# Three reorderings in a two-layer encoder trunk: two query pairs, a query pair's weights in spare tiles, and an early second FFN gate

## The chip, the cores and the metric

The kernel runs on one core of one Trainium2 chip. The metric is the device time of one execution in microseconds (us). A TensorE matmul instruction, a ScalarE (ACT) activation, a VectorE (DVE) or GpSimd (POOL) operation and a DMA issued by SyncE (SP) each run on their own engine, in that engine's program order, and wait for each other by semaphores that count up.

## The reference, cut to what matters

The program is an encoder trunk of two layers over 512 tokens of width 1024, in float32. Layer 0 mixes tokens by windowed attention with grouped queries, layer 1 by latent attention, and each is followed by a SwiGLU feed-forward network (FFN) of width 2816:

```python
h = x
for i in range(2):
    hn = rmsnorm(h, norm_mix[i])
    h = h + (windowed_gqa if i == 0 else mla)(hn, ...)     # 16 heads of 64, 4 key heads, |t - s| <= 128
    hn = rmsnorm(h, norm_ffn[i])
    g, u = split(hn @ w_gu[i])                             # 1024 -> 2 x 2816
    h = h + (silu(g) * u) @ w_down[i]
return rmsnorm(h, final_norm)
```

The kernel keeps full precision by splitting every factor of a product into a rounded high part and a remainder, x = hi + lo, and by taking three matmuls, hi·lo, lo·hi and hi·hi, for each product.

## The kernel before, in words

**Weights.** Weight blocks (1024 x 128, 512 KB) stream through two slots. SP loads a block into `w_raw[s]`, POOL (in a few places ACT) rounds it into `w_hi[s]`, VectorE subtracts for `w_lo[s]`, and TensorE uses both. The semaphores `w_in`, `w_hi_ready`, `w_ready` and `w_used` count these four steps over all blocks in one order. A split into `w_hi[s]` waits until TensorE has used the block that was in the slot before; a load into `w_raw[s]` waits until the remainder of the block that was in it is taken (`w_ready`). The helpers are `load` (L413 on SP, L346 is its wait), `w_split_hi` (POOL, L502) and `w_split_lo` (DVE, L2068); `product` (L1318, L1321, L1322) is the three matmuls.

**The first layer's attention.** TensorE's order is written out by hand. The first two query blocks (heads 0 to 3) have tiles and banks of their own and are multiplied before the values. Then comes `a_v(0)` (values of the first 128 tokens), `a_scores(0, 0)` and `a_scores(0, 1)` (scores of the first block of group 0, L1463), and `a_v(1)` to `a_v(3)`. From then on the 16 attention blocks b (4 groups of heads, 4 blocks of queries each) overlap: scores of b, transposes of b - 1 (`a_turn`, L1479), values of b - 2 (`a_values`, L1494 and L1495), and between them, as filler, the products of the later query blocks (`a_q_step(m, k)`, two for each later group). The first filler product, m = 2, is the third query block in all and the first block of the second group's pair (the pair number `C_Q // 2`); it waits for `w_ready` to reach `C_Q + 1` and for `a_v_lo(2)`.

The other engines follow written lists as well. VectorE takes a query block out of its bank with `a_q_out(m)` (L2205, into one half of `q_tmp`), ACT rounds it with `a_q_hi(m)` (L911), and VectorE subtracts in `a_q_lo(m)` (L2212); `q_ready` counts the remainders, and the scores of half i of group 0 wait for `i + 1` of them. For each attention block VectorE takes maxima (`a_max`, L2227), ACT exponentials (`a_exp`, L929), VectorE reciprocals (`a_invert`, L2236), and POOL normalises four heads (`a_normalise`, L576), for which `a_turn` waits. In the first block POOL did the two splits of the pair `C_Q // 2` after the four normalisings; VectorE took both remainders after `a_v_lo(3)` (L2218).

**The FFN.** Each layer's FFN runs in two halves of 11 hidden blocks. For block j TensorE makes the gate product (slot 0) and the up product (slot 1). VectorE multiplies the gate by the norm's factor `rs_t` into `gate_t` (L2378), ACT takes Silu into `gate_s` (L1041), POOL multiplies `gate_s` by `rs_t` (L663), VectorE multiplies the up product by it into `hid` (L2389), ACT rounds `hid` into `f_hi` (L1044), and VectorE subtracts into `f_lo` (L2391). `proj_free` counts the gates and `hid`s in their order; the product number u waits for all but the last of those before it. In the first half of a layer the four products of blocks 0 and 1 start before the norm is known (`part`): those of block 0 lie in banks 0 and 1, those of block 1 in banks 6 and 7, and from block 2 on a loop alternates banks 6 and 7 (`project`, which waits for `w_ready` and `proj_free`). VectorE's function `hidden` (in its `ffn_half`) does one block:

```python
wait(dve, w_used, 2 * c2 + 2 * j + 1)
...
dve.tensor_tensor(gate_t[:], banks[0 if first else 6][:], rs_t[:], ALU.mult).then_inc(proj_free, 1)
if first:
    w_split_lo(c2 + j + 2, 0, cols)
else:
    w_split_lo(c2 + j + 1, 1, cols)
...
dve.tensor_tensor(hid[:], banks[1 if first else 7][:], gate_s[:], ALU.mult).then_inc(proj_free, 1)
```

Of the kernel before, what the change touches and what calls it, by code (L numbers as in the profile page):

```python
# [22 lines left out]
F32 = mybir.dt.float32  # L23
F32R = mybir.dt.float32r
# [5 lines left out]
P = 128  # L30
# [104 lines left out]
def build(nc, x, positions, norm_mix, norm_ffn, a_w_qkv, a_sink, a_w_o, b_w_in, b_g_q, b_g_kv,  # L135
          b_w_uq, b_w_ukv, b_w_o, ffn_w_gu, ffn_w_down, final_norm, out):
    ctx = ExitStack()
    with ctx:
# [13 lines left out]
        def region(start, specs):  # L152

            tiles, at = [], start
            for name, shape, dtype in specs:
# [38 lines left out]

        (x_sq,) = region(scratch + 4 * 1024, [("x_sq", [P, NT, D], F32)])

        (q_tmp, aq_hi, aq_lo, ks_hi, ks_lo, kx_hi, kx_lo, s_a, apt_hi, apt_lo, av, oa_tmp, oa_sum) = \
            region(scratch, [
                ("q_tmp", [P, 2, T], F32), ("aq_hi", [P, 2, 2, T], F32R), ("aq_lo", [P, 2, 2, T], F32R),
                ("ks_hi", [P, 2, T], F32R), ("ks_lo", [P, 2, T], F32R),  # L200
                ("kx_hi", [P, 2, T], F32R), ("kx_lo", [P, 2, T], F32R),
                ("s_a", [P, 2, HG, SA], F32),
                ("apt_hi", [P, 2, 3, T], F32R), ("apt_lo", [P, 2, 3, T], F32R),
                ("av", [P, NT, GROUPS, 2 * HD], F32R), ("oa_tmp", [P, 2 * P], F32), ("oa_sum", [P, 2 * P], F32)])
        near = [tile_at(f"near{qb}", [P, 3 * P], F32, scratch + scratch_size + qb * 4 * SLOT + 4 * W_COLS)[0]
                for qb in range(NT)]

# [134 lines left out]
        def wait(eng, s, value):  # L342

            eng.wait_ge(s, value)
            if not isinstance(value, int):
                eng.nop(nofuse=True)  # L346
# [5 lines left out]
        def f(ap):  # L352
            return ap.bitcast(F32)
# [142 lines left out]
        def _(pool):  # L496
            def w_split_hi(c2, s, cols, kv=False):

                wait(pool, w_in[s], 16 * c2 + 16)
                if not (isinstance(c2, int) and c2 == 0):  # L500
                    wait(pool, w_used, 2 * c2 + s - 1)
                pool.tensor_scalar(split_part(w_hi, s, cols, kv), raw_part(s, cols, kv), 1.0, 1.0, ALU.mult, ALU.mult) \  # L502
                    .then_inc(w_hi_ready, 1)
# [66 lines left out]
            def a_normalise(b, hd):  # L570

                u = 4 * b + hd
                if hd % 2 == 0:
                    pool.wait_ge(rsum_ready, u + 2)
                view = s_a[:, b % 2, hd, 1:1 + a_keys(b)[1] * P]
                pool.tensor_scalar(view, view, stat[:, 2, u % 8:u % 8 + 1], 1.0, ALU.mult, ALU.mult).then_inc(p_ready, 1)  # L576
# [13 lines left out]
            for b in range(A_BLOCKS):  # L590
                g, n = divmod(b, NT)
                if n == 0:
                    if b >= 3:
                        a_o_split(b - 3)
                    a_normalise(b, 0)
                    a_normalise(b, 1)
                    a_normalise(b, 2)
                    a_normalise(b, 3)
                    if b + 2 < A_BLOCKS:
                        a_sink_column(b + 2)  # L600
                    if g:
                        a_w_lo(C_Q // 2 + g, 1)
                elif n == 1:
                    a_normalise(b, 0)
                    a_normalise(b, 1)
                    a_normalise(b, 2)
                    a_normalise(b, 3)
                    if b >= 3:
                        a_o_split(b - 3)
                    if b + 2 < A_BLOCKS:  # L610
                        a_sink_column(b + 2)
                elif n == 2:
                    a_normalise(b, 0)
                    a_normalise(b, 1)
                    a_normalise(b, 2)
                    a_normalise(b, 3)
                    if b >= 3:
                        a_o_split(b - 3)
                    if g < GROUPS - 1:
                        a_w_lo(C_Q // 2 + g + 1, 0)  # L620
                    if b + 2 < A_BLOCKS:
                        a_sink_column(b + 2)
                else:
                    a_normalise(b, 0)
                    a_normalise(b, 1)
                    a_normalise(b, 2)
                    a_normalise(b, 3)
                    if b + 2 < A_BLOCKS:
                        a_sink_column(b + 2)
                    if b >= 3:  # L630
                        a_o_split(b - 3)
                if b == 0:
                    w_split_hi(C_Q // 2, 0, W_COLS)
                    w_split_hi(C_Q // 2, 1, W_COLS)
            a_o_split(A_BLOCKS - 3)
            a_o_split(A_BLOCKS - 2)
# [190 lines left out]
        def _(act):  # L827
# [207 lines left out]
            def ffn_half(layer, half, n):  # L1035
                u0 = (U_FFN0, U_FFN1)[layer] + half * C_HALF
                j0 = (2 * layer + half) * HALF
                with act.Fori(0, HALF) as j:

                    wait(act, proj_free, u0 + 2 * j + 1)  # L1040
                    act.activation(gate_s[:], gate_t[:], ACT.Silu).then_inc(silu_ready, 1)  # L1041

                    wait(act, proj_free, u0 + 2 * j + 2)
                    act.activation(f_hi[:, j, :], hid[:], ACT.Copy).then_inc(f_hi_ready, 1)  # L1044
                if n is not None:
                    with act.Fori(0, KD // 2 - (n.gain is None)) as i:
                        for s in range(2):
                            split_x(n, 2 * i + s, s, h_fin[:, s, :] if n.gain is None else None)
# [266 lines left out]
        def _(pe):  # L1315
            def product(o, lh, ll, rh, rl, start, stop, mark=False):

                first = pe.matmul(o, ll, rh, start=start, stop=False)  # L1318
                if mark:
                    first.then_inc(w_used, 1)  # L1320
                pe.matmul(o, lh, rl, start=False, stop=False)  # L1321
                return pe.matmul(o, lh, rh, start=False, stop=stop)  # L1322

            def w_block(s, cols, k):

                return w_hi[s][:, k * cols:(k + 1) * cols], w_lo[s][:, k * cols:(k + 1) * cols]
# [172 lines left out]
            def a_q_step(m, k):  # L1499

                c = C_Q + m - 2
                if k == 0:
                    pe.wait_ge(w_ready, c + 1)
                    if m == 2:
                        pe.wait_ge(v_ready, 3)
                    else:
                        pe.wait_ge(q_tmp_ready, m)
                wh, wl = w_block(m % 2, P, k)
                last = product(banks[6][:], wh, wl, x_hi[:, k, :], x_lo[:, k, :], k == 0, k == KD - 1)
                if k == KD - 1:  # L1510
                    last.then_inc(w_used, 1)
# [552 lines left out]
        def _(dve):  # L2064
# [133 lines left out]
            def a_q_out(m):  # L2198

                if m < 2:  # L2200
                    dve.wait_ge(q01_used, m + 1)
                else:
                    dve.wait_ge(w_used, C_Q + m - 1)
                    dve.wait_ge(q_ready, m - 1)
                dve.scalar_tensor_tensor(q_tmp[:, m % 2, :], banks[3 + m if m < 2 else 6][:], q_gain[:, m:m + 1], rs_t[:],  # L2205
                                         ALU.mult, ALU.mult).then_inc(q_tmp_ready, 1)
# [53 lines left out]
            ot_lo_q = ot_lo[:].rearrange("p (g a) (n q) -> p g a n q", a=2, n=NT)  # L2260
            ot_hi_q = ot_hi[:].rearrange("p (g a) (n q) -> p g a n q", a=2, n=NT)
            a_q_out(0)
            a_q_lo(0)
            a_q_out(1)
            a_q_lo(1)
            dve.wait_ge(near_p, 3 * NT)
            a_v_lo(0)
# [4 lines left out]
            a_invert(0, 0)  # L2272
            a_v_lo(1)
            a_invert(0, 1)
            a_v_lo(2)
            a_v_lo(3)
            w_split_lo(C_Q // 2, 0, W_COLS)
            w_split_lo(C_Q // 2, 1, W_COLS)
            for b in range(1, A_BLOCKS):
                g, n = divmod(b, NT)  # L2280
# [81 lines left out]
            def ffn_half(layer, half, n, next_cols, mid=None):  # L2362
# [3 lines left out]
                def hidden(j, cols, first=False, second=False):  # L2366
                    if not second:
                        w_split_lo(c2 + j + 1, 0, cols)
                    if first:

                        invert_n(norms[2 * layer + 1])
                        w_split_lo(c2 + j + 1, 1, cols)
                        take_rs_t(norms[2 * layer + 1])

                    wait(dve, w_used, 2 * c2 + 2 * j + 1)
                    if not (isinstance(j, int) and j0 + j == 0):
                        wait(dve, silu_ready, j0 + j)
                    dve.tensor_tensor(gate_t[:], banks[0 if first else 6][:], rs_t[:], ALU.mult).then_inc(proj_free, 1)  # L2378
                    if first:

                        w_split_lo(c2 + j + 2, 0, cols)
                    else:
                        w_split_lo(c2 + j + 1, 1, cols)

                    wait(dve, w_used, 2 * c2 + 2 * j + 2)
                    wait(dve, silu_rs_ready, j0 + j + 1)
                    if not (isinstance(j, int) and j0 + j == 0):
                        wait(dve, f_ready, j0 + j)
                    dve.tensor_tensor(hid[:], banks[1 if first else 7][:], gate_s[:], ALU.mult).then_inc(proj_free, 1)  # L2389
                    wait(dve, f_hi_ready, j0 + j + 1)  # L2390
                    dve.tensor_tensor(f_lo[:, j, :], hid[:], f(f_hi[:, j, :]), ALU.subtract).then_inc(f_ready, 1)  # L2391
# [494 lines left out]
```

## Time and profile before

| what | us |
|---|---|
| median of 3 runs (lowest, highest) | 1177.7 (1176.38, 1177.74) |
| the profiled execution's own time | 1178.11 |
| span of the profiled execution, first to last instruction | 1176.3 |
| busy: TensorE matmuls, weight loads | 1146.1, 955.6 |
| busy: VectorE, ACT, POOL | 608.2, 361.2, 454.6 |

The profile counts an engine as busy while an instruction runs; TensorE's matmuls overlap, so the start of one to the start of the next tells more than a duration. The timeline lists instructions in order of their start (in us from the span's start), each with its duration, engine, line, operation, output and inputs, shape and count; in brackets stand the idle time of the engine just before it and the instruction that ended this idle time. The list of waits sums such idle times over pairs of instructions.

### The profile page before, as it was taken

The numbers are of one execution on the slowest core, as the hardware profiler recorded it, in microseconds if no ns is written. First come the engines' busy times: TensorE is split into PE (matmuls) and PEld (weight loads), VectorE is DVE, ScalarE is ACT, GpSimd is POOL, SyncE is SP. The second block draws the span as 40 slices with busy tenths as digits, with TensorE's granted clock in tenths as the row PEclk, the third lists the DMA queues.
The fourth block names the chain that finished last, engine by engine and source line by source line (L and its number), as shares of the span: only waits on it lengthen the run. The fifth ranks groups of instructions, "written<-read, shape, count | busy, mean of one in ns | idle before, by whom it ended". The sixth has DMA issues, their size and how long they took to land.

```text
span 1176.3 us, 17004 instructions
## 1 busy us (share of the span) xinstructions
PE 1146.1 (97%) x5625; PEld 955.6 (81%) x5625; DVE 608.2 (52%) x1028; ACT 361.2 (31%) x720; POOL 454.6 (39%) x475
## 2 busy tenths in 40 slices
PE   7999999999999999999989999999999999999997
PEld 6877678788888888888978888878788888888886
DVE  5688854433424434455379888654434333343433
ACT  6288822222100111111167777522222100111102
POOL 2367744333312332344146455553333311323352
PEclk9999999999999999999999999999999999999999
DMA  7311122333432333333211001033333432333321
GB/s 189 103 42 37 36 73 82 97 89 107 117 98 72 90 106 89 112 96 95 82 39 39 17 21 36 19 108 90 94 103 91 121 91 79 100 89 107 113 84 72
DMA packets 177088, 97.78 MB, mean 83 GB/s; under 512 B 8848, under 2 KB 173200, under 8 KB 177040
## 3 DMA queue, kind: packets, MB, share of 16 engines
q1 hardware_dynamic: 177040, 97.17, 28.2%
q8 instruction: 27, 0.44, 0.2%
q14 instruction: 21, 0.17, 0.0%
HBM read 94.01 MB, written 2.10 MB: 82 GB/s over the span
## 4 chain that ended last, share of the span: by engine, by line
PE 89%; DVE 4%; ACT 2%; issue 2%; POOL 2%; DMA 1%; ACTq 0%; SPq 0%; DVEq 0%; POOLq 0%
PE bank L1318 27%; PE bank L1322 26%; PE bank L1321 26%; PE bank L1875 2%; PE bank L1894 1%; PE bank L1897 1%; PE bank L1479 1%; PE bank L1463 1%; POOL w_hi L502 1%; DVE w_lo L2068 1%; PE bank L1494 1%; PE bank L1825 1%; PE bank L1495 1%; DMA x_n<-in_x 1%; ACT s_a L929 0%
## 5 line engine op out<-in xcount | busy, mean ns | idle before, releaser
L2068 DVE TENSOR_TENSOR w_lo<-w_raw,w_hi 128x1024 fp32r<-128x1024 f32 (+2 forms) x142 | 191.5, 1350 | 289.2 <-POOL w_hi L502 289.1
L502 POOL TENSOR_SCALAR w_hi<-w_raw 128x1024 fp32r<-128x1024 f32 (+3 forms) x150 | 174.3, 1162 | 392.2 <-PE bank L1322 392.1
L1318 PE MATMUL bank<-x_hi,w_lo 128*128 128x512 f32 x768 | 300.6, 391 | 2.9 <-DVE gate_t L2378 1.8
L1322 PE MATMUL bank<-x_hi,w_hi 128*128 128x512 f32 x768 | 299.0, 389 | 0.0
L1321 PE MATMUL bank<-x_lo,w_hi 128*128 128x512 f32 x768 | 298.9, 389 | 0.0
L1318 PEld LDWEIGHTS bank<-x_hi,w_lo 128*128 128x128 f32 x768 | 144.2, 188 | 33.4 <-DVE gate_t L2378 2.6
L1322 PEld LDWEIGHTS bank<-x_hi,w_hi 128*128 128x128 f32 x768 | 144.2, 188 | 30.0
L1321 PEld LDWEIGHTS bank<-x_lo,w_hi 128*128 128x128 f32 x768 | 144.2, 188 | 29.5
L1318 PE MATMUL bank<-f_hi,w_lo 128*128 128x512 f32 (+1 forms) x363 | 139.9, 386 | 1.1 <-DVE f_lo L2391 1.1
L1322 PE MATMUL bank<-f_hi,w_hi 128*128 128x512 f32 (+1 forms) x363 | 139.0, 383 | 0.0
L1321 PE MATMUL bank<-f_lo,w_hi 128*128 128x512 f32 (+1 forms) x363 | 138.9, 383 | 0.0
L663 POOL TENSOR_TENSOR gate_s<-gate_s,rs_t 128x512 f32<-128x512 f32 x44 | 56.8, 1291 | 140.7 <-ACT gate_s L1041 140.7
L1044 ACT ACTIVATE f_hi<-hid 128x512 f32 x44 | 27.8, 633 | 202.5 <-DVE hid L2389 202.5
L2353 DVE TENSOR_TENSOR h<-h,bank 128x512 f32 (+1 forms) x40 | 27.5, 688 | 117.8 <-PE bank L1322 117.8
L1318 PEld LDWEIGHTS bank<-f_hi,w_lo 128*128 128x128 f32 x363 | 68.2, 188 | 15.1 <-DVE f_lo L2391 2.0
L1322 PEld LDWEIGHTS bank<-f_hi,w_hi 128*128 128x128 f32 x363 | 68.2, 188 | 13.3
L1321 PEld LDWEIGHTS bank<-f_lo,w_hi 128*128 128x128 f32 x363 | 68.2, 188 | 13.2
L1041 ACT ACTIVATE gate_s<-gate_t 128x512 f32<-128x512 f32 x44 | 27.8, 632 | 159.4 <-DVE gate_t L2378 159.2
L732 POOL TENSOR_SCALAR s_b<-s_b,stat 128x512 f32<-128x512 f32 x64 | 45.0, 710 | 62.8 <-DVE stat L2347 62.8
L516 POOL TENSOR_TENSOR ss<-ss,sq 128x512 f32<-128x512 f32 x27 | 51.0, 1889 | 32.8 <-ACT sq L839 32.5
L1318 PE MATMUL bank<-ot_hi,w_lo 128*128 128x512 f32 x128 | 51.7, 404 | 4.6 <-DVE w_lo L2068 3.3
L1041 ACT ACT_TABLE_LOAD x22 | 28.2, 1283 | 83.1 <-DVE gate_t L2378 83.1
(251 smaller groups left out, 1861.3 us busy)
## 6 DMA issues: line engine op xcount, KB each, us to landing
w_raw<-in_ffn_w_gu SPq DMA_DIRECT2D x88, 512.0 KB, 3.8
w_raw<-in_ffn_w_down SPq DMA_DIRECT2D x32, 704.0 KB, 4.5
w_raw<-in_a_w_qkv SPq DMA_DIRECT2D x10, 512.0 KB, 4.1
w_raw<-in_a_w_o SPq DMA_DIRECT2D x8, 512.0 KB, 3.7
w_raw<-in_b_w_o SPq DMA_DIRECT2D x8, 512.0 KB, 3.7
w_raw<-in_b_w_in SPq DMA_DIRECT2D x4, 672.0 KB, 4.1
w_raw<-in_b_w_uq SPq DMA_DIRECT2D x4, 576.0 KB, 4.0
x_n<-in_x SPq DMA_DIRECT2D x4, 512.0 KB, 5.4
```

Source lines behind the costliest of these rows:

```text
L502: pool.tensor_scalar(split_part(w_hi, s, cols, kv), raw_part(s, cols, kv), 1.0, 1.0, ALU.mult, ALU.mult) \
L516: pool.tensor_tensor(n.ss[:], n.ss[:], n.sq[:, b, :], ALU.add).then_inc(ss_ready, 1)
L663: pool.tensor_tensor(gate_s[:], gate_s[:], rs_t[:], ALU.mult).then_inc(silu_rs_ready, 1)
L732: pool.tensor_scalar(view, view, stat[:, 2, u % 8:u % 8 + 1], 1.0, ALU.mult, ALU.mult) \
L1041: act.activation(gate_s[:], gate_t[:], ACT.Silu).then_inc(silu_ready, 1)
L1044: act.activation(f_hi[:, j, :], hid[:], ACT.Copy).then_inc(f_hi_ready, 1)
L1318: first = pe.matmul(o, ll, rh, start=start, stop=False)
L1321: pe.matmul(o, lh, rl, start=False, stop=False)
L1322: return pe.matmul(o, lh, rh, start=False, stop=stop)
L1875: last = pe.transpose(banks[3 + u % 2][:, qb * P:(qb + 1) * P], s_b[:, hd % 2, qb, i * P:(i + 1) * P], ident[:])
L2068: dve.tensor_tensor(split_part(w_lo, s, cols, kv), raw_part(s, cols, kv), f(split_part(w_hi, s, cols, kv)), ALU.subtract) \
L2353: dve.tensor_tensor(dst, h[:, m, :], banks[6 + bank_s][:], ALU.add).then_inc(proj_free, 1)
```

## The change

It has three parts. In the first half of each layer's FFN, VectorE takes the second gate right after the first, ahead of the remainder of block 2's weights and of the first `hid`; ACT's count for the first `hid` becomes 3, so its step 0 stands ahead of the loop. The first block of the pair `C_Q // 2` is split into tiles of its own, `spare_hi` and `spare_lo`: on POOL between the second and the third normalising of the first attention block, without the wait for TensorE, and on VectorE after the second reciprocal, ahead of `a_v_lo(2)` and `a_v_lo(3)`; `a_q_step` reads them for m = 2. And VectorE takes both first query blocks out of their banks before it takes the first remainder.

```diff
@@ tiles
                 ("av", [P, NT, GROUPS, 2 * HD], F32R), ("oa_tmp", [P, 2 * P], F32), ("oa_sum", [P, 2 * P], F32),
+                ("spare_hi", [P, W_COLS], F32R), ("spare_lo", [P, W_COLS], F32R)])
@@ POOL
                     a_normalise(b, 0)
                     a_normalise(b, 1)
+                    if b == 0:
+                        pool.wait_ge(w_in[0], 16 * (C_Q // 2) + 16)
+                        pool.tensor_scalar(spare_hi[:], w_raw[0][:, 0:W_COLS], 1.0, 1.0, ALU.mult, ALU.mult) \
+                            .then_inc(w_hi_ready, 1)
                     a_normalise(b, 2)
                     a_normalise(b, 3)
...
                 if b == 0:
-                    w_split_hi(C_Q // 2, 0, W_COLS)
                     w_split_hi(C_Q // 2, 1, W_COLS)
@@ ACT, ffn_half
-                with act.Fori(0, HALF) as j:
+                def hidden(j, gates):
                     wait(act, proj_free, u0 + 2 * j + 1)
                     act.activation(gate_s[:], gate_t[:], ACT.Silu).then_inc(silu_ready, 1)
-                    wait(act, proj_free, u0 + 2 * j + 2)
+                    wait(act, proj_free, u0 + 2 * j + gates)
                     act.activation(f_hi[:, j, :], hid[:], ACT.Copy).then_inc(f_hi_ready, 1)
+                hidden(0, 3 if half == 0 else 2)
+                with act.Fori(1, HALF) as j:
+                    hidden(j, 2)
@@ TensorE, a_q_step
                 wh, wl = w_block(m % 2, P, k)
+                if m == 2:
+                    wh, wl = spare_hi[:, k * P:(k + 1) * P], spare_lo[:, k * P:(k + 1) * P]
@@ VectorE, attention
             a_q_out(0)
+            a_q_out(1)
             a_q_lo(0)
-            a_q_out(1)
             a_q_lo(1)
...
             a_invert(0, 1)
+            dve.wait_ge(w_hi_ready, C_Q + 1)
+            dve.tensor_tensor(spare_lo[:], w_raw[0][:, 0:W_COLS], f(spare_hi[:]), ALU.subtract).then_inc(w_ready, 1)
             a_v_lo(2)
             a_v_lo(3)
-            w_split_lo(C_Q // 2, 0, W_COLS)
             w_split_lo(C_Q // 2, 1, W_COLS)
@@ VectorE, ffn_half's hidden
-                    wait(dve, w_used, 2 * c2 + 2 * j + 1)
-                    if not (isinstance(j, int) and j0 + j == 0):
-                        wait(dve, silu_ready, j0 + j)
-                    dve.tensor_tensor(gate_t[:], banks[0 if first else 6][:], rs_t[:], ALU.mult).then_inc(proj_free, 1)
+                    def gate(j, bank):
+                        wait(dve, w_used, 2 * c2 + 2 * j + 1)
+                        if not (isinstance(j, int) and j0 + j == 0):
+                            wait(dve, silu_ready, j0 + j)
+                        dve.tensor_tensor(gate_t[:], banks[bank][:], rs_t[:], ALU.mult).then_inc(proj_free, 1)
+                    if not second:
+                        gate(j, 0 if first else 6)
                     if first:
+                        gate(j + 1, 6)
                         w_split_lo(c2 + j + 2, 0, cols)
```

## Rows read from the trace of the kernel before

**Rows 1.** The page, its first part: busy us, share, instructions of each engine.

```profile
PE 1146.1 (97%) x5625; PEld 955.6 (81%) x5625; DVE 608.2 (52%) x1028; ACT 361.2 (31%) x720; POOL 454.6 (39%) x475
```

**Rows 2.** The waits of TensorE over the span: us in total, times, longest.

```profile
PE bank L1318 <- DVE w_lo L2068: 4.4, 3, 2.0
PE bank L1318 <- DVE gate_t L2378: 1.8, 2, 0.9
...
PE bank L1479 <- POOL s_a L576: 0.3, 1, 0.3
```

**Rows 3.** Timeline of TensorE at the first two score groups: start, duration.

```profile
40.16 0.28 PE L1463 MATMUL bank<-ks_lo,aq_hi 64*128 64x256 f32 x1
...
40.28 0.28 PE L1463 MATMUL bank<-ks_hi,aq_hi 64*128 64x256 f32 x1
...
41.46 0.35 PE L1463 MATMUL bank<-ks_hi,aq_lo 64*128 64x256 f32 x1 [0.90 <-DVE aq_lo L2212]
```

**Rows 4.** Timeline of VectorE and ACT, 37 to 41 us.

```profile
37.07 0.74 DVE L2205 SCALAR_TENSOR_TENSOR q_tmp<-bank,q_gain,rs_t 128x512 f32<-128x512 f32 x1
...
37.91 0.63 ACT L911 ACTIVATE aq_hi<-q_tmp 128x512 fp32r<-128x512 f32 x1 [9.20 <-DVE q_tmp L2205]
...
40.62 0.69 DVE L2212 TENSOR_TENSOR aq_lo<-q_tmp,aq_hi 128x512 fp32r<-128x512 f32 x1 [0.70 <-ACT aq_hi L911]
```

**Rows 5.** Timeline of TensorE, transposes and next product, twice.

```profile
52.07 1.09 PE L1479 MATMUL bank<-ident,s_a 128*128 128x128 f32 x8
54.25 0.50 PE L1318 MATMUL bank<-x_hi,w_lo 128*128 128x512 f32 x1 [1.09 <-DVE w_lo L2068]
...
61.15 1.09 PE L1479 MATMUL bank<-ident,s_a 128*128 128x128 f32 x8
62.00 0.48 PE L1318 MATMUL bank<-x_hi,w_lo 128*128 128x512 f32 x1
```

**Rows 6.** Timeline of SP, POOL and VectorE, 35 to 52 us.

```profile
35.84 0.37 SPq L413 DMA_DIRECT2D w_raw<-in_a_w_qkv  x1
...
43.67 0.94 POOL L576 TENSOR_SCALAR s_a<-s_a,stat 128x256 f32<-128x256 f32 x2 [5.88 <-DVE stat L2236]
...
46.73 0.17 DVE L2236 RECIPROCAL stat<-stat 128x2 f32<-128x2 f32 x1 [0.56 <-ACT s_a L929]
...
48.56 0.48 DVE L2218 SCALAR_TENSOR_TENSOR av<-bank,rs_n,av 128x256 fp32r<-128x256 f32 x1 [1.67 <-ACT av L920]
...
51.06 2.07 POOL L502 TENSOR_SCALAR w_hi<-w_raw 128x1024 fp32r<-128x1024 f32 x2 [2.99 <-PE bank L1322]
```

**Rows 7.** Line L2068, 50 to 56 us: ns min/median/max, first and last start.

```profile
L2068 DVE TENSOR_TENSOR w_lo<-w_raw,w_hi x2: 1210/1632/2053, 52.1 to 54.1; 128x1024 fp32r<-128x1024 f32 x2
```

**Rows 8.** The tile w_raw, 35 to 43 us: issue to landing of its loads.

```profile
DMA to landing us min/median/max: 3.6/4.2/4.7
```

**Rows 9.** Timeline of TensorE, end of the fourth FFN product and the fifth.

```profile
213.43 0.39 PE L1322 MATMUL bank<-x_hi,w_hi 128*128 128x512 f32 x1
...
214.79 0.39 PE L1322 MATMUL bank<-x_hi,w_hi 128*128 128x512 f32 x1
216.07 0.50 PE L1318 MATMUL bank<-x_hi,w_lo 128*128 128x512 f32 x1 [0.89 <-DVE gate_t L2378]
```

**Rows 10.** Timeline of ACT, POOL and VectorE, 208 to 220 us.

```profile
208.52 1.28 ACT L1041 ACT_TABLE_LOAD   x1 [4.89 <-DVE gate_t L2378]
209.81 0.63 ACT L1041 ACTIVATE gate_s<-gate_t 128x512 f32<-128x512 f32 x1
...
210.92 1.29 POOL L663 TENSOR_TENSOR gate_s<-gate_s,rs_t 128x512 f32<-128x512 f32 x1
210.99 2.30 DVE L2068 TENSOR_TENSOR w_lo<-w_raw,w_hi 128x1024 fp32r<-128x1024 f32 x1 [2.55 <-POOL w_hi L502]
213.21 0.68 DVE L2389 TENSOR_TENSOR hid<-bank,gate_s 128x512 f32<-128x512 f32 x1
...
219.49 0.69 DVE L2389 TENSOR_TENSOR hid<-bank,gate_s 128x512 f32<-128x512 f32 x1 [1.84 <-POOL gate_s L663]
```

More of the change, by code:

```diff
@@ L195, in build @@
         (x_sq,) = region(scratch + 4 * 1024, [("x_sq", [P, NT, D], F32)])
-        (q_tmp, aq_hi, aq_lo, ks_hi, ks_lo, kx_hi, kx_lo, s_a, apt_hi, apt_lo, av, oa_tmp, oa_sum) = \
+        (q_tmp, aq_hi, aq_lo, ks_hi, ks_lo, kx_hi, kx_lo, s_a, apt_hi, apt_lo, av, oa_tmp, oa_sum,
+         spare_hi, spare_lo) = \
             region(scratch, [
@@ L203, in build @@
                 ("apt_hi", [P, 2, 3, T], F32R), ("apt_lo", [P, 2, 3, T], F32R),
-                ("av", [P, NT, GROUPS, 2 * HD], F32R), ("oa_tmp", [P, 2 * P], F32), ("oa_sum", [P, 2 * P], F32)])
+                ("av", [P, NT, GROUPS, 2 * HD], F32R), ("oa_tmp", [P, 2 * P], F32), ("oa_sum", [P, 2 * P], F32),
+                ("spare_hi", [P, W_COLS], F32R), ("spare_lo", [P, W_COLS], F32R)])
         near = [tile_at(f"near{qb}", [P, 3 * P], F32, scratch + scratch_size + qb * 4 * SLOT + 4 * W_COLS)[0]
```

## The prediction, made before the change was run

> **What bounds the kernel now.** I read the page first: TensorE is busy for 97% of the span [rows 1], so time can only be won where TensorE stands still. The second view, the waits of TensorE, says where that is: three waits for a low part of weights, 4.4 us together, two for gate_t of 0.9 us, and one of 0.3 us for the normalising on POOL [rows 2]. Third, the timeline of TensorE around each wait gives what is really lost: the step across the wait, less the step that the same pair of instructions takes without one. The change touches four such places; TensorE's own work stays as it is.
>
> The profiled execution took 1178.11 us for a span of 1176.3, so 1.8 lie around it; the median of the three runs, 1177.7, is 0.4 below it. I take the sum off the median. About 0.2%, 2.4 us, is what a measurement of this kernel can tell from no change.
>
> **Taking two query pairs out first.** The step from the first score group to the second is 41.46 − 40.28 = 1.18 us, where neighbouring steps take 0.12: 1.06 us are lost, and the row names aq_lo as the releaser [rows 3]. VectorE's order is the cause: a_q_out(1) is queued behind a_q_lo(0), which waits for ScalarE. In the new order a_q_out(1) follows a_q_out(0) at 37.81 and ends near 38.55 (0.74 long); aq_hi(1) follows aq_hi(0), 38.54 to 39.17; a_q_lo(0) runs from 38.6 to 39.3 as now, and a_q_lo(1) from 39.3 to 40.0 instead of 40.62 to 41.31 [rows 4]. TensorE would ask for it at 40.40, so 0.4 us of cover are left and the whole 1.06 goes. Nothing else reads q_tmp in between, as its two halves are separate buffers. What stands behind it (a_v, the first maxima) depends on TensorE or on this chain and comes earlier too. Ends: 0 if another input of these scores is late, 1.16 if the slow first steps after a stall go too. I take 1.06, since scores(0, 0), which wait for the same keys, ran before 40.28.
>
> **The third pair in spare tiles.** Between the first block's transposes and the first product of the third query pair lie 54.25 − 52.07 = 2.18 us; the same two stand 0.85 apart one block later, so 1.33 us are lost, to w_lo [rows 5]. The POOL split of that pair starts at 51.06, released by TensorE (it overwrites the value weights that a_v(3) still reads), and its remainder from 52.1 takes 2.05 us instead of the 1.21 of the next one, because POOL's second split runs beside it until 53.1 [rows 6, 7]. In spare tiles nothing is overwritten: only the load must be there. It is issued at 35.8 and lands 4.7 us later at most, at 40.5 [rows 6, 8]. POOL does the split after its second normalising (43.67 + 0.94 = 44.61, up to 1 us earlier with the part above), in 1.04 us, so it ends before 45.7. VectorE takes the remainder after its reciprocal at 46.73 (about 45.8 with the shift): 1.21 us, or 2.15 if POOL's next two normalisings (0.94) go first, so it ends between 47.0 and 48.1. Behind it on VectorE wait a_v_lo(2) (48.56 now; it also gates this product, through v_ready) and a_v_lo(3); behind the split on POOL wait two normalisings and a sink column, which end by 49 at the worst. TensorE asks for the transposes at 51.0 and for the product at 51.9, so 2 us or more of cover stay under each. The second pair's remainder then has no POOL split beside it: TensorE releases its split at 50.0, and it is done at 52.3 instead of 55.3. VectorE reaches the next block's maxima 3.0 us earlier, where TensorE needs 2.4. On the SP queue the next two loads go out with the two remainders, the first near 47, into a slot that nobody reads any more; nothing else is queued there. Ends: 0 and 1.4; I take 1.33.
>
> **The second gate ahead of the first product.** After the fourth product TensorE steps 216.07 − 214.79 = 1.28 us, where steps take (214.79 − 213.43) / 6 = 0.227: 1.05 us lost, and as much in the second layer, since the list of waits counts two [rows 2, 9]. The releaser is the second gate_t, which stands on VectorE behind w_lo, hid and f_lo. Moved ahead of them, it needs the third product (the fourth's 24 steps begin 5.4 us before 215.0, so it is done by about 209.8) and Silu(0), which ends at 210.44; it then runs about 0.7 us, to 211.2. Queued behind it is w_lo. That one now starts at 210.99 but takes 2.30 us and ends 1.08 after POOL's product on gate_s, 210.92 to 212.21. Started at 211.2 it should still end at 213.29, and hid follows from 213.21 to 213.89 as before [rows 10]. So the gate lies under a stall of VectorE. If that stall were not there, w_lo would end at 212.4; if POOL held up the gate as well, until 212.2, hid would end near 214.8. TensorE's next product now waits for hid(0) instead of the gate, and wants it at 214.79 + 0.23 = 215.02. All three cases are in time.
>
> Next in line is hid(1), which frees the bank of the product after that one. TensorE will ask at 215.02 + 24 × 0.227 = 220.47; hid(1) ended at 219.49 + 0.68 = 220.17 even with its gate only just ahead of 216.07 [rows 9, 10]. So 0.3 us are left if nothing on that chain improves. Silu(1) no longer waits for that gate but for f_hi(0), near 214.7 (hid's 213.89, a hop, and a ScalarE pass of 0.63), so it may come 1.3 us earlier; POOL's product then has to let w_lo pass, and the slack is nearer 0.7. The table load takes 1.28 us and Silu starts 0.01 after it [rows 10]. The Trainium skill's page "ScalarE: Activation LUTs", section "What ACT_TABLE_LOAD costs", puts a switch at 2.66 us, a drain included; no row here shows the drain, and by the page Silu(1) would start near 217.4 and the slack would stay at 0.3, the sum being the same. ScalarE's loop, which now starts at 1 with step 0 written out, adds no operation. Ends: 0 to 1.17 a layer (with the slow first step after the stall); I take 1.05, twice.
>
> **Sum.** 1.06 + 1.33 + 2.10 = 4.5 us, up to 4.9 at the upper ends; I take 4.6. 1177.7 − 4.6 = **1173.1 us** (1173.5 on the scale of the profiled execution).
>
> **Rivals.**
> (a) The FFN stall only moves, to hid(0) or hid(1). For it: the 0.3 us bound, and the in-order wait for Silu(0) with w_lo, hid and f_lo behind it. Against it: the working above, row by row. All of it lost leaves 2.4 gained: 1175.3. 9%, half of it within 0.2%.
> (b) The spare split comes late, from the load or from POOL, and TensorE waits as before: 3.2 gained, 1174.5. Against it are 3 us between landing and use. 8%.
> (c) Slower: VectorE and POOL hold each other up more often in the attention blocks after 54 us, which VectorE enters 0.6 us earlier against TensorE. One such case costs 2.30 − 1.21 = 1.1 us [rows 7, 10]. It decides from the fifth that reaches TensorE; to be slower by over 0.2% takes seven, 1180.8. Against it: TensorE waits for POOL's normalising once in the whole run, 0.3 us [rows 2]. The Trainium skill, "SBUF — State Buffer", section "SBUF: two separate sides", says that whichever of the two engines starts first holds a shared pair of ports for its whole instruction; the 2.30 agrees, and no row tells who starts first in the new order. 3%.
> (d) The change does not do what it says: a later wait that does not follow TensorE, for a load perhaps, takes the 4.6 back: 1177.7. Against it: weights are waited for in three places only, and this is one of them [rows 2]. 4%.
>
> **How the numbers follow.** The forecast keeps 76%. Faster by over 0.2% (below 1175.3): 76 + 8 and part of (a), less the edge of the forecast's own spread, 87%. Within 0.2%: the rest of (a), (d) and that edge, 10%. Slower: 3%. The range starts at the lowest run of before less the largest sum, 1176.4 − 4.9 = 1171.5, rounded to 1171.4, and reaches past (b) and (a) to 1175.6.
>
> **What would show it.** In the new profile the gate_t waits and the aq_lo wait are gone from TensorE's list, and the w_lo waits are two, not three. The step from transposes to product is near 0.85, from scores to scores near 0.12, and the fourth and fifth products of both layers' first halves follow each other at 0.23. The spare split starts on POOL near 44 and its remainder ends by 48; hid(0) keeps its distance to the fourth product. I am wrong if TensorE waits for hid or for the normalising instead, if w_lo after the early gate ends well after its old place, or if the four places have closed and the time is still above 1174.5.

## The result, and the profile after

The changed kernel takes **1170.05 us** (median of 5 runs, 1169.63 to 1171.36); the kernel before took 1176.38 beside it (5 runs, 1175.35 to 1177.74). The ratio is 0.9944 [0.9933, 0.9956]: 6.3 us faster, where 4.6 were forecast, and below the range. The profiled execution took 1171.16 us for a span of 1169.4, against 1178.11 and 1176.3.

The page of the kernel after, its parts 1 and 4: busy us, share and instructions of each engine, and the chain that ended last by engine.

```profile
PE 1143.9 (98%) x5625; PEld 955.1 (82%) x5625; DVE 609.6 (52%) x1028; ACT 335.4 (29%) x700; POOL 451.0 (39%) x475
...
PE 94%; ACT 2%; DVE 2%; POOL 1%; DMA 1%; issue 0%; SPq 0%; ACTq 0%; DVEq 0%; POOLq 0%
```

TensorE, VectorE and POOL have the instructions that they had [rows 1]. ScalarE (ACT) has 20 fewer, 720 to 700, and 25.8 us less work. Nothing in the prediction removes an operation from ScalarE, so this number is the first to follow up.

The waits of TensorE after (us in total, times, longest), the rows that answer to [rows 2]:

```profile
PE bank L1327 <- DVE w_lo L2079: 3.3, 2, 2.0
...
PE bank L1488 <- POOL s_a L578: 0.3, 1, 0.3
```

Two waits for w_lo are left instead of three, the wait for POOL is as it was, and there is no row for gate_t or aq_lo any more. A further row is gone that stood in the list before and that the prediction doesn't name:

```profile
PE bank L1318 <- DVE f_lo L2391: 1.1, 2, 0.6
```

Both traces hold the same 5625 TensorE matmuls in the same order, so the start of each can be set against its old start. The gain grows in steps, at these places (us):

| matmul | before | after | gain so far |
|---|---|---|---|
| last of the first score group | 40.28 | 39.94 | 0.34 (the input landed earlier) |
| first of the second score group | 41.46 | 40.05 | 1.41 |
| first of the third query pair | 54.25 | 51.42 | 2.83 |
| last of that block | 59.57 | 56.86 | 2.71 |
| first of the fifth FFN product, layer 0 | 216.07 | 212.27 | 3.80 |
| down product that takes the last f_lo, layer 0 | 321.67 | 316.99 | 4.68 |
| fifth FFN product, layer 1 | 825.22 | 819.27 | 5.95 |
| down product that takes the last f_lo, layer 1 | 930.81 | 923.99 | 6.82 |

Behind each stall the first matmuls are slow as well, so each step grows by about 0.1 a few matmuls later. The four forecast places give 1.07, 1.34, and 1.06 in each layer, 1.19 with the slow matmuls. The two rows on f_lo give 0.74 and 0.73 at once, 0.89 and 0.87 with the slow matmuls, and nobody had forecast them.

The forecast places after, on TensorE's timeline (start, duration): the score groups [rows 3], transposes and third query pair [rows 5], and the fourth and fifth FFN product [rows 9].

```profile
39.94 0.28 PE L1472 MATMUL bank<-ks_hi,aq_hi 64*128 64x256 f32 x1
...
40.05 0.28 PE L1472 MATMUL bank<-ks_hi,aq_lo 64*128 64x256 f32 x1
...
50.58 1.09 PE L1488 MATMUL bank<-ident,s_a 128*128 128x128 f32 x8
51.42 0.48 PE L1327 MATMUL bank<-x_hi,spare_lo 128*128 128x512 f32 x1
...
212.05 0.39 PE L1331 MATMUL bank<-x_hi,w_hi 128*128 128x512 f32 x1
212.27 0.39 PE L1327 MATMUL bank<-x_hi,w_lo 128*128 128x512 f32 x1
```

The steps are 0.11, 0.84 and 0.22 us; they were 1.18, 2.18 and 1.28.

For the place that was not forecast, the last hidden block of the first FFN half, here is the chain on ScalarE, POOL and VectorE before (start, duration, idle time ahead and its releaser):

```profile
312.42 0.68 DVE L2378 TENSOR_TENSOR gate_t<-bank,rs_t 128x512 f32<-128x512 f32 x1
...
313.18 1.28 ACT L1041 ACT_TABLE_LOAD   x1 [4.47 <-DVE gate_t L2378]
314.48 0.63 ACT L1041 ACTIVATE gate_s<-gate_t 128x512 f32<-128x512 f32 x1
...
320.92 0.69 DVE L2391 TENSOR_TENSOR f_lo<-hid,f_hi 128x512 fp32r<-128x512 f32 x1 [0.83 <-ACT f_hi L1044]
...
321.67 0.50 PE L1318 MATMUL bank<-f_hi,w_lo 128*128 128x512 f32 x1 [0.58 <-DVE f_lo L2391]
```

And after:

```profile
308.02 0.68 DVE L2391 TENSOR_TENSOR gate_t<-bank,rs_t 128x512 f32<-128x512 f32 x1
...
308.80 0.63 ACT L1046 ACTIVATE gate_s<-gate_t 128x512 f32<-128x512 f32 x1 [5.38 <-DVE gate_t L2391]
...
315.25 0.69 DVE L2408 TENSOR_TENSOR f_lo<-hid,f_hi 128x512 fp32r<-128x512 f32 x1 [0.83 <-ACT f_hi L1049]
...
316.99 0.39 PE L1327 MATMUL bank<-f_hi,w_lo 128*128 128x512 f32 x1
```

Before, the table load of 1.28 us stands between the end of gate_t (313.10) and Silu (314.48); after, Silu starts 0.10 behind gate_t. From the start of gate_t to the start of f_lo it was 8.50 us and is 7.23, so f_lo is out at 315.94, 1.05 ahead of the matmul that wants it; before, TensorE stood 0.97 − 0.23 = 0.74 us for it (last two steps 320.70 and 321.67). The groups of ScalarE by form count these loads, before and after (count, then busy us and mean ns):

```profile
L1041 ACT ACT_TABLE_LOAD x22 | 28.2, 1283 | 83.1 <-DVE gate_t L2378 83.1
```

```profile
L1046 ACT ACT_TABLE_LOAD x2 | 2.6, 1283 | 0.0
```

22 is 11 steps of the loop in each layer's first half. Written out, step 0 makes the load, and the loop behind it starts and goes round with Silu's table in place. The load that is left no longer stands between gate_t and Silu: it runs right behind ScalarE's last operation for the norm, while ScalarE has to wait for gate_t anyway, here in the first layer after the change:

```profile
200.67 0.21 ACT L850 ACTIVATE ms_n<-ms_n 128x8 f32<-128x8 f32 x1 [7.68 <-DVE ms_n L2122]
200.90 1.28 ACT L1046 ACT_TABLE_LOAD   x1
...
205.73 0.63 ACT L1046 ACTIVATE gate_s<-gate_t 128x512 f32<-128x512 f32 x1 [3.55 <-DVE gate_t L2391]
```

### The profile page after: what moved, and what is told of

Read it like the earlier page. It is cut to its first block, busy times and chain, and to the rows that moved or that the text cites. A ratio compares the mean times of both kernels' runs of the same rounds, so it can differ in the third digit from the quotient of the medians.

```text
span 1169.4 us, 16955 instructions
## 1 busy us (share of the span) xinstructions
PE 1143.9 (98%) x5625; PEld 955.1 (82%) x5625; DVE 609.6 (52%) x1028; ACT 335.4 (29%) x700; POOL 451.0 (39%) x475
## 4 chain that ended last, share of the span: by engine, by line
PE 94%; ACT 2%; DVE 2%; POOL 1%; DMA 1%; issue 0%; SPq 0%; ACTq 0%; DVEq 0%; POOLq 0%
PE bank L1327 28%; PE bank L1331 28%; PE bank L1330 28%; PE bank L1886 2%; PE bank L1905 1%; PE bank L1908 1%; PE bank L1488 1%; PE bank L1472 1%; PE bank L1503 1%; DMA gains<-in_norm_mix 1%; PE bank L1836 1%; PE bank L1504 1%; ACT s_a L934 0%; PE bank L1671 0%; POOL lat L715 0%
## 5 line engine op out<-in xcount | busy, mean ns | idle before, releaser
L504 POOL TENSOR_SCALAR w_hi<-w_raw 128x1024 fp32r<-128x1024 f32 (+3 forms) x149 | 169.0, 1135 | 417.4 <-PE bank L1331 417.3
L1327 PE MATMUL bank<-x_hi,w_lo 128*128 128x512 f32 x760 | 297.1, 391 | 0.0
L1331 PE MATMUL bank<-x_hi,w_hi 128*128 128x512 f32 x760 | 295.9, 389 | 0.0
L1330 PE MATMUL bank<-x_lo,w_hi 128*128 128x512 f32 x760 | 295.8, 389 | 0.0
L1049 ACT ACTIVATE f_hi<-hid 128x512 f32 (+1 forms) x44 | 27.8, 633 | 214.2 <-DVE hid L2406 214.2
L2408 DVE TENSOR_TENSOR f_lo<-hid,f_hi 128x512 f32 (+1 forms) x44 | 30.5, 693 | 41.8 <-ACT f_hi L1049 41.8
```

## The experiments

**Theory:** the 4.6 us came as worked out, and the surplus is the table load that left ScalarE's loop with step 0. **Rival:** the early gate itself put the whole half on another footing, so that f_lo came in time.

**Step 0 of ScalarE's loop written out, and nothing else** (`e1_peel`, on the kernel before):

```diff
-                with act.Fori(0, HALF) as j:
-                    ...
+                def hidden(j, gates):
+                    ...
+                hidden(0, 2)
+                with act.Fori(1, HALF) as j:
+                    hidden(j, 2)
```

> The kernel before with ScalarE's FFN step 0 written out ahead of its loop, and nothing else (no early gate). Theory (the loop carried the table loads): table loads at the Silu line fall from 22 to 2, the two waits of TensorE for f_lo at the first down product (0.97 and about the same in the second layer, where steps take 0.23) vanish, the two gate_t waits of 0.9 us stay or shrink a little; gain 1.5 to 1.8 us, ratio 0.9985. Rival (the early gate shifted the phase of the whole half and so removed the f_lo wait): the f_lo waits stay, gain 0, ratio 1.000.

Measured: 1174.40 us (11 runs, 1173.64 to 1175.69) against 1176.84 (15 runs), ratio 0.9982 [0.9973, 0.9991]. Its waits of TensorE have no f_lo, and its ScalarE two loads:

```profile
PE bank L1322 <- DVE gate_t L2382: 1.5, 2, 0.8
```

```profile
L1041 ACT ACT_TABLE_LOAD x2 | 2.6, 1283 | 0.0
```

Start against start, the gain grows by 0.89 and 0.87 at the f_lo places of the two layers, and by 0.14 and 0.15 at the gate places, where the waits shrank from 1.8 to 1.5 us together. There the written-out copy of step 0 starts 0.03 us behind the end of `hid`, where it took 0.17 in the loop. So the loop's edit alone is worth 2.05 us, somewhat more than the 1.5 to 1.8 expected (the medians lie 2.4 apart), and the f_lo gain needs no early gate. The rival falls.

**The whole change with ScalarE's loop left whole** (`e2_nopeel`): the early gate isn't counted, and the first `hid` counts two.

```diff
-                hidden(0, 3 if half == 0 else 2)
-                with act.Fori(1, HALF) as j:
-                    hidden(j, 2)
+                with act.Fori(0, HALF) as j:
+                    ...
@@ VectorE
-                        gate(j + 1, 6)
+                        gate(j + 1, 6, count=False)
```

> The changed kernel with ScalarE's loop as it was before (11 steps, none written out); the early gate leaves its count to the first hid, which counts two. Theory: 22 table loads return at the Silu line, the f_lo waits at the first down product return (0.8 to 0.9 us of TensorE each), the gate_t, aq_lo and first w_lo waits stay gone; gain over the kernel before 4.6 us (ratio 0.9961), 1.7 less than the whole change. Rival: no f_lo wait, gain 6.3 (ratio 0.9946). A side reading: Silu(1) stands behind a table load again, and hid(1) should still end before TensorE asks for its bank, with 0.3 to 0.7 us left.

Measured: 1172.07 us (5 runs, 1171.17 to 1172.73), ratio 0.9962 [0.9948, 0.9976], which is 4.8 us less than the 1176.84 beside it. The f_lo waits and the 22 loads are back; gate_t, aq_lo and the third w_lo stay away:

```profile
PE bank L1323 <- DVE f_lo L2406: 1.0, 2, 0.5
```

```profile
L1046 ACT ACT_TABLE_LOAD x22 | 28.2, 1283 | 79.1 <-DVE gate_t L2387 79.1
```

This is the change as it had been costed, and it gives the forecast's 4.6 within what the runs can tell. The side reading came out better than expected: the second block's `hid` ends at 216.86, and TensorE asks for its bank at 212.30 + 24 × 0.227 = 217.75, so 0.9 us are left instead of 0.3 to 0.7.

**Each forecast part by itself**, in single runs. `e3_pairs` is the kernel before with `a_q_out(1)` ahead of `a_q_lo(0)`:

```diff
             a_q_out(0)
+            a_q_out(1)
             a_q_lo(0)
-            a_q_out(1)
             a_q_lo(1)
```

> The kernel before with the two query blocks taken out first, alone. Theory: the step between the first two score groups falls from 1.18 to 0.12 us and the step into the next values product is not longer: TensorE is 1.1 to 1.2 us earlier at the third filler product and at every later place, apart from what the start of the run adds. Rival (something later takes it back): less than 0.5 us of it is left at 150 us.

`e4_spare` has the spare tiles alone, that is the diff's part on GpSimd, TensorE's `if m == 2`, and on VectorE:

```diff
+            dve.wait_ge(w_hi_ready, C_Q + 1)
+            dve.tensor_tensor(spare_lo[:], w_raw[0][:, 0:W_COLS], f(spare_hi[:]), ALU.subtract).then_inc(w_ready, 1)
...
-            w_split_lo(C_Q // 2, 0, W_COLS)
```

> The kernel before with the spare tiles alone. Theory: the step from the first block's transposes to the first query product falls from 2.18 to 0.85 us, 1.3 us earlier from there on to the end. Rival (the split comes late, or POOL's and VectorE's collisions move): a step above 1.2, or less than 0.8 us left at 150 us.

`e5_gate` has the early gate alone, with ScalarE's loop whole and the counts as in `e2_nopeel`:

```diff
                     if first:
+                        gate(j + 1, 6, count=False)
```

> The kernel before with the second gate ahead of the first remainder alone; ScalarE's loop stays whole, with its 22 table loads. Theory (the gate pays by itself what the forecast gave it, 1.05 us a layer, and the shorter last hidden block comes from ScalarE's loop alone): TensorE's two waits for gate_t (2.0 us together) go, its two waits for f_lo (1.1 us) stay, ACT_TABLE_LOAD on the Silu line stays x22, span 2.0 to 2.4 us under that of the kernel before where the granted clock of the two profiles is the same. Rival (the early gate carries the f_lo gain too): the f_lo waits go with it and the span is 3.7 us or more shorter.

TensorE's timeline at the place of `e3_pairs`, the two score groups:

```profile
40.41 0.28 PE L1463 MATMUL bank<-ks_hi,aq_hi 64*128 64x256 f32 x1
...
40.53 0.28 PE L1463 MATMUL bank<-ks_hi,aq_lo 64*128 64x256 f32 x1
```

At that of `e4_spare`, transposes and third pair:

```profile
51.82 1.09 PE L1484 MATMUL bank<-ident,s_a 128*128 128x128 f32 x8
52.66 0.48 PE L1323 MATMUL bank<-x_hi,spare_lo 128*128 128x512 f32 x1
```

And the waits and loads that stay in `e5_gate`:

```profile
PE bank L1318 <- DVE f_lo L2398: 1.0, 2, 0.5
```

```profile
L1041 ACT ACT_TABLE_LOAD x22 | 28.2, 1283 | 79.1 <-DVE gate_t L2379 79.1
```

The steps across the places are 0.12 and 0.84, as in the whole change, so 1.06 and 1.34 are won by each part alone. At 150 us TensorE is 1.11 and 1.54 us ahead of before (the first score group had come 0.14 later and 0.11 earlier), so the rival of neither came. `e5_gate` (1175.42 us in one run, span 1173.6) gains 1.2 us at 216.07 and 1.2 at 825.22, with no gate_t row left; of its 2.7 us in all most of the other 0.3 is the input that landed earlier (0.2). `e3_pairs` and `e4_spare` took 1175.23 and 1174.81 us in their single runs, with spans 2.9 and 3.3 us under that of before; 1.6 us of each are not the edit's but the clock's, as the last section shows, and a total of one run would have misled here by more than the edit is worth.

**A version that beats both** (`e6_ahead`): the kernel after, and in each layer the first block of the second pair of output-projection blocks is split ahead in tiles that are free then, so that the two w_lo waits that are left have no cause. `ahead_high` stands on GpSimd ahead of the split of the last but one attention block (layer 0) and ahead of the phase (layer 1).

```diff
+            def ahead_high(c0):
+                pool.wait_ge(w_in[0], 16 * (c0 // 2 + 1) + 16)
+                pool.tensor_scalar(ahead_hi[c0 == C_WOB], w_raw[0][:, 0:W_COLS], 1.0, 1.0, ALU.mult, ALU.mult) \
+                    .then_inc(w_hi_ready, 1)
...
@@ VectorE: before wo_phase (layer 0), before the last o_add (layer 1)
+            def ahead_low(c0):
+                dve.wait_ge(w_hi_ready, c0 + 3)
+                dve.tensor_tensor(ahead_lo[c0 == C_WOB], w_raw[0][:, 0:W_COLS], f(ahead_hi[c0 == C_WOB]),
+                                  ALU.subtract).then_inc(w_ready, 1)
...
@@ TensorE, wo_phase
-                with pe.Fori(1, KD // 2) as i:
+                for s in range(2):
+                    project(c0 // 2 + 1, s, s, u0 + 2, ot_hi, ot_lo, ahead=None if s else c0 == C_WOB)
+                with pe.Fori(2, KD // 2) as i:
```

> The kernel after the change, and in each layer the first block of the second pair of output-projection blocks is split into high and low part in spare tiles ahead of that phase (the rounding on GpSimd behind the last but two or the last split of the attention, the remainder on VectorE behind or ahead of its last attention sums), so that TensorE doesn't wait for w_lo there. Theory: the wait of 1.30 us at 156.32 goes wholly; of the wait of 1.98 us at 761.72 about 0.4 us stays, now for the bank that VectorE's addition at 759.25 (0.69 us) frees; together 2.9 us less than after, or 1167.2 us at the median. The fall of the granted clock to 0.5 behind the wait of 1.98 us, where the profile of after loses 1.6 us, does not appear; runs that had it gain that as well, so that the median may come down to 1166 us and the runs lie within 0.1 per cent. Rival 1 (the fall of the clock has nothing to do with that wait): the granted clock is 0.5 for some 3.4 us at about 760 again. Rival 2 (the work ahead delays the last attention sums, which TensorE waits for with 1.28 us at 151.97): that wait grows by what the spare work takes and the gain is under 1.5 us.

It ran beside the kernel after, again:

> The kernel after the change again, beside the run with the blocks split ahead, so that the two have the same runs of the kernel before. Theory: 1169.6 to 1171.4 us again, ratio 0.994; if the profile shows the clock of 0.5 behind the wait for w_lo at 762 us its span is 1169.4 us, if not about 1.6 us less.

Measured: **1166.39 us** (4 runs, 1165.92 to 1166.69), ratio to before 0.9910 [0.9895, 0.9925], and 1171.07 us for the kernel after (5 runs, 1169.60 to 1171.41), ratio 0.9945 [0.9931, 0.9958]. TensorE at the two places in `e6_ahead`:

```profile
154.61 0.40 PE L1342 MATMUL bank<-ot_hi,w_hi 128*128 128x512 f32 x1
154.85 0.39 PE L1338 MATMUL bank<-ot_hi,spare_lo 128*128 128x512 f32 x1
...
757.90 0.39 PE L1342 MATMUL bank<-ot_hi,w_hi 128*128 128x512 f32 x1
758.47 0.47 PE L1338 MATMUL bank<-ot_hi,cq_lo 128*128 128x512 f32 x1 [0.18 <-DVE h L2380]
```

The first wait is gone whole. Of the second, 0.57 − 0.23 = 0.34 us is left, for the bank that VectorE's addition frees, near the 0.4 expected. The wait for the last attention sums, 1.28 us before it, is 1.28 still, so rival 2 falls. Against the trace of after the gain is 1.6 us at the first place, of which 1.4 is left at the end of that block, 1.8 at the second and 1.6 behind it, where the clock now stays up (rival 1 falls in this profile).

## Why the prediction was too cautious

**Query pairs: right.** 1.06 was taken, 1.07 came, and `e3_pairs` has it alone.

**Spare tiles: right, in size and order.** 1.33 was taken and 1.34 came. The split ran on POOL from 43.63 to 44.68, as forecast, and its remainder from 45.32 to 46.53, half a us ahead of the window given (an end between 47.0 and 48.1). The collision that was allowed for fell on the other engine: VectorE's remainder started at 45.32 and took its plain 1.21 us, and POOL's two normalisings, at 45.50, took 1.83 instead of 0.94.

```profile
45.32 1.21 DVE L2287 TENSOR_TENSOR spare_lo<-w_raw,spare_hi 128x1024 fp32r<-128x1024 f32 x1
...
45.50 1.83 POOL L578 TENSOR_SCALAR s_a<-s_a,stat 128x256 f32<-128x256 f32 x2 [0.82 <-DVE stat L2247]
```

That is how the Trainium skill, "SBUF — State Buffer", section "SBUF: two separate sides", has it: the engine that starts first keeps the shared ports and the other waits. TensorE asked for the transposes 3 us later, so nobody waited. The small loss is that the 24 matmuls of this block now step 0.233 us instead of 0.227, 0.12 us over the block, in `e4_spare` too. The same loss stands in `e6_ahead` at the block that reads `spare_hi` and `spare_lo` in the first layer's output projection, and not at its second-layer block, which reads a part of `cq_hi` and `cq_lo` and steps 0.227 again. So it goes with the two spare tiles and not with splitting ahead; why is open.

**Early gate: right.** 1.05 a layer was taken, 1.06 came, 1.19 with the slow matmuls behind the stall. The gate started at 207.03, released by the third product. It was forecast to stand behind Silu(0) with its table load, and in `e2_nopeel`, which has that load, it does (Silu ends at 207.72, the gate starts at 207.83). w_lo behind the gate again took 2.30 us (208.24 to 210.54, POOL's product first), `hid` followed at 210.46, 1.59 us ahead of the last matmul of the fourth product as before (1.58). `hid` of the second block ended at 216.58, and TensorE asked for its bank at 212.27 + 24 × 0.227 = 217.72: 1.1 us of slack instead of 0.3 to 0.7. Most of that is not the missing table load: `e2_nopeel`, with the load, has 0.9. So the slack was put too low, on the safe side.

**ScalarE's loop: wrong, and this is the step that failed.** The prediction says: "ScalarE's loop, which now starts at 1 with step 0 written out, adds no operation." It adds none, but it removes 20, and the edit was costed at nothing because only what it adds was asked. A table load ahead of Silu stood in [rows 10] and was taken as part of every Silu. Yet Silu and the copy alternate in the loop, and the trace of before has the load ahead of Silu alone and 22 times for 44 Silus: the other halves' loops had none. That pointed to a load that belongs to the loop's entry and is paid in each step. Two rules of the Trainium skill fit the counts: "ScalarE: Activation LUTs", section "Table sets: the hidden batching unit", lets the compiler put a load before every activation that needs one, and "ScalarE activation tables: per-element evaluation and per-set limits", section "Table sets in the compiler and the runtime", has it place the loads per block. That the loop's body is such a block was not tested beyond the counts, 22 with the loop whole (before, `e2_nopeel`, `e5_gate`) and 2 with step 0 ahead of it (after, `e1_peel`), and the place of the load that is left, ahead of the wait for gate_t and no longer behind it.

**Where a shorter chain pays.** Most of those 25.6 us lie under TensorE's work. They count once in each layer, at the last hidden block of the first half, where the next product needs its f_lo: 0.89 and 0.87 us, 1.76 in all. The forecast and this make 4.6 + 1.76 = 6.36, and 6.33 was measured. That the two meet so closely is luck: the interval of the ratio reaches from 5.2 to 7.9 us, and the two traces differ by 6.6 when the earlier input is taken off. The f_lo row of 1.1 us stood in the view that the prediction read first for stalls, and it was left out because no edit seemed to reach it.

**The price of a table.** The prediction set the 2.66 us of the Trainium skill ("ScalarE: Activation LUTs", section "What ACT_TABLE_LOAD costs") beside the row's 1.28. Here the chain from gate_t to f_lo became 8.50 − 7.23 = 1.27 us shorter, the load alone (1.28), so no drain shows in it. Nor does one show where a load stands between two activations: in the trace of before, at 20.84, one starts 0.02 us behind a copy, and the square root of the norm starts 0.01 us behind the load.

**The base.** The forecast's time is 3.1 us above the result. 1.7 of it is the surplus; the other 1.3 is that the sum was taken off the median of three runs, 1177.7, where the five beside the kernel after have 1176.4. The range began at the lowest run shown less the largest sum, so that alone would not have left it. Two figures of the working are off by less than 0.1 us, the end of hid(1) (220.17 for 220.18) and what rival (b) leaves (3.2 for 3.27), which changes nothing.

**The rivals.** None came. (a) `hid` has its slack; (b) the load and the split were 5 us early; (c) TensorE's wait for POOL's normalising is one of 0.3 us, as before; (d) no later wait took the gain back: the w_lo waits that are left are 1.3 and 2.0 us, as they were.

## What to carry to other kernels

Ask of a rewritten loop what it removes as well as what it adds: writing a loop's first step out ahead of it can take a table load out of every later step, and a count of table loads that is the trip count of a loop with one function in it is worth an edit by itself. Then follow each shorter chain to the place where something is late for TensorE, and look for that place in the list of waits even if no edit names it. Before a forecast, look at how far the runs of the kernel lie apart: here the clock alone moved a run by 1.6 us, a quarter of the gain.

## What the hardware showed that was not expected

In the profiles of before, after and `e1_peel` TensorE's granted clock fell from 1.0 (2.4 GHz) to 0.5 (1.2 GHz) for a short stretch in the output projection of the second layer, just behind TensorE's wait of 1.98 us for w_lo. Before, on TensorE's timeline:

```profile
764.20 0.39 PE L1322 MATMUL bank<-ot_hi,w_hi 128*128 128x512 f32 x1
766.56 0.49 PE L1318 MATMUL bank<-ot_hi,w_lo 128*128 128x512 f32 x1 [1.98 <-DVE w_lo L2068]
...
767.60 0.63 PE L1321 MATMUL bank<-ot_lo,w_hi 128*128 128x512 f32 x1
768.03 0.63 PE L1322 MATMUL bank<-ot_hi,w_hi 128*128 128x512 f32 x1
```

The matmuls behind the wait step 0.23 us at first and 0.43 from 767.60 on. The stretches of 4 us behind that wait, by windows (length, busy us of TensorE, its loads, VectorE, ScalarE and POOL, granted clock, DMA share, GB/s), in after, where the wait ends at 761.72, in `e4_spare`, where it ends at 764.91, and in `e6_ahead`, where it ends at 758.47 (the stretch around it and the next one):

```profile
762.00:766.00 4.00, 4.00 (x12) 3.10 (x12) 3.17 (x4) 1.24 (x2) 2.70 (x3) 0.59 0.47 135
```

```profile
766.00:770.00 4.00, 4.00 (x19) 3.32 (x18) 2.37 (x3) 1.25 (x2) 2.63 (x2) 1.00 0.55 157
```

```profile
758.00:762.00 4.00, 3.82 (x18) 2.93 (x17) 2.04 (x4) 2.27 (x4) 1.68 (x2) 1.00 0.00 0
762.00:766.00 4.00, 4.00 (x19) 3.34 (x18) 3.58 (x4) 0.79 (x2) 2.82 (x2) 1.00 0.45 121
```

With the clock down 12 matmuls start in 4 us instead of 19, and it costs 1.6 us. In the profiles of `e2_nopeel`, `e3_pairs` and `e4_spare` it did not fall, though the same wait of 1.98 us stands there; it did in `e5_gate` and in the second profile of after. So it comes in some executions, and the times show it: the five later runs of after lie at 1169.60 and 1169.63 us (mean granted clock 0.998) and at 1171.07 to 1171.41 (0.997). In `e6_ahead`, where 0.34 us of that wait are left, the clock stays at 1.00, and its four runs lie within 0.8 us, all at 0.998. That the wait lets the clock fall is made likely by this, one profile without a fall (and three more run times like its own) against five falls in eight profiles with the wait. It is not shown, since that edit moves work of POOL and VectorE as well, and what decides between executions is open.
